# RWKV tiles on one core: the turns of the operands and of the first masked inverse as products with a 64x64 unit matrix

## The chip, the core and the metric

The kernel runs on one core of one Trainium2 chip. The metric is the device time of one execution in microseconds (us). Engines are called PE (TensorE), DVE (VectorE), ACT (ScalarE), POOL (GpSimd) and SP (SyncE, which issues most DMAs); PEld is PE's loading of weights, which overlaps PE's products.

## What is computed

Two layers of a diffusion backbone over 1024 latent tokens and 256 context tokens, width 1024, all in float32. The first layer mixes by pooling and a Fourier transform, the second by windowed attention and by RWKV-7 time mixing; each layer ends in a gated MLP. The change lies in the RWKV mixing alone. Its reference, cut to the scan, run once per direction with 8 heads of 64 channels:

```python
def step(S, xs):
    w_t, kk_t, a_t, k_t, v_t, r_t = xs
    sa = jnp.einsum('bhvk,bhk->bhv', S, kk_t)
    S = S * w_t[:, :, None, :] - sa[..., None] * (kk_t * a_t)[:, :, None, :] + v_t[..., None] * k_t[:, :, None, :]
    y = None if r_t is None else jnp.einsum('bhvk,bhk->bhv', S, r_t)
    return S, y
```

The latent scan of a direction starts from that direction's last context state.

## The kernel before, in words

The program is a row of phases, one after the other: start, pooling and Fourier mixer, first MLP, attention, RWKV (function `rwkv_phase`, from L2252), second MLP. No phase begins before the one ahead of it is over.

**Tiles.** RWKV doesn't step token by token. Tokens are cut into chunks of 64, and a tile is 128 tokens (two chunks) of two heads (128 channels), in both directions at once; there are 4 pairs of heads with 10 tiles each, 40 tiles. Every tile goes through 15 steps, numbered n = 0 to 14. Step 0 turns the operands (L2717 to L2723): seven transposes of 128x128 against the full unit matrix `K.eye` put rw_ar (two directions), rw_beta, rw_kappa (two each) and rw_v token-major into the tile's two PSUM banks; ACT copies them out (rw_az L2931, rw_ts L2933). Step 1 multiplies pairs (L2731); DVE masks them into rw_ts (L3146) and writes the first masked inverse rw_xt (`XT0`, L3150). Step 2 makes the crossed products (L2739), which DVE copies under a mask into rw_m (`M`, L3155). Steps 3 to 12 refine the inverse in five rounds: products with M on PE (L2754, odd steps), DVE's masked copy to rw_px (L3160), squares on PE (L2775, L2782, even steps), ACT's copy to rw_x (`XX`, L2945). Step 3 also turns XT0 with two more 128x128 transposes (L2760) into the shared bank B2, and ACT copies that to rw_x (L2937), where step 4 needs it. Step 13 (L2796) needs the last copy to rw_x of step 12; ACT copies its result to rw_tw (L2955). Step 14 (L2806 to L2821) makes the chunk's matrices, which DVE copies (L3170 to L3177).

**The order.** Time is cut into slots k. A new tile begins every 5 slots (`GAP`), so three tiles are under way: age 0 ("N") in steps 0 to 4, age 1 ("M") in 5 to 9, age 2 ("O") in 10 to 14. In slot k the tile of age 0 does step k modulo 5, that of age 1 the step 5 higher, that of age 2 the step 10 higher. Three tables written out by hand say in which order each engine takes the three tiles and its other work within a slot; an engine never leaves this order, and all waits are on semaphores:

```python
PE_ORDER = ["rMbON", "rbONM", "OrbMN", "OrMbN", "ObrMN",
            "bNOMr", "rNOMb", "OMbNr", "OrbMN", "bOrNM"]
ACT_ORDER = ["qcglkOMNsd", "OkNqcsgldM", "sqNOdMlcgk", "qsgOkdMNlc", "qdlgsckOMN",
             "cMNlgOkqds", "kscldMNOqg", "dsNlkqgOMc", "gksOcNMlqd", "cgkdsNMqOl"]
DVE_ORDER = ["NbOpMf", "bONfpM", "fObMpN", "pOfbNM", "ObNfMp",
             "NbpOMf", "MpONbf", "OMNfbp", "bMONpf", "NbpOMf"]
```

The entry is k modulo 10. On PE, "b" (`background`, bank B1) holds the scan over the chunks and the spread of norms, "r" (`rows`, bank B2) the low-rank products, the sums of squares (slot 1) and the gates. On ACT, "l" and "k" in slot 2 are the second low-rank activations (L2863 to L2867) and the keys (L2891); in slot 3, step 13's copy L2955 is the "O". SP loads the operands of a group of two tiles ahead and waits for `turned` before it loads rw_v again (L2536); POOL raises sums of squares to a power and waits for `b2_read`. `B2_USED` counts the uses of bank B2, XT0's turn among them; every reader and writer of B2 waits by these counts.

Of the kernel before, what the change touches and what calls it, by code (L numbers as in the profile page):

```python
# [2251 lines left out]
def rwkv_phase(K):  # L2252
# [5 lines left out]
    def sems(name, n=NS):  # L2258
        return [K.sem(f"rw_{name}{s}") for s in range(n)]
    turned, tm_out, pairs, masked, xt0_out, crossed, m_out = [sems(n) for n in (  # L2260
        "turned", "tm_out", "pairs", "masked", "xt0_out", "crossed", "m_out")]
    p_done, p_out, sq_done, xt_out, z_done, z_out, w_done, w_out, o_done, o_out, y_out = [sems(n) for n in (
# [42 lines left out]
    def tile_at(k, age):  # L2305

        i = k // GAP - age
        return (i, k % GAP + GAP * age) if 0 <= i < TILES else None
# [65 lines left out]

    def turn_at(k):

        for age in range(NS):
            x = tile_at(k, age)
            if x is not None and x[1] == 3:
                return x  # L2380
        return None

    def side(j, h, d):
# [14 lines left out]
    for k in range(FIRST, LAST):  # L2398
        B1_USED[k] = sum(uses_b1(x) for x in range(FIRST, k))
        B2_USED[k] = sum(uses_b2(x) + (turn_at(x) is not None) for x in range(FIRST, k))  # L2400

# [7 lines left out]

    def b2_rows(k):  # L2410

        return B2_USED[k] + (turn_at(k) is not None)

    def b2_after(k):

        return b2_rows(k) + uses_b2(k)

    def x_read(i):

        return B2_USED[GAP * i + 3] + 1  # L2420

# [56 lines left out]
    def bank(s, b):  # L2478
        return K.ps[:, s // 2, 2 * (s % 2) + b, :]

    def banks(s):
        return K.ps[:, s // 2, 2 * (s % 2):2 * (s % 2) + 2, :]
# [17 lines left out]
    with nc.Block() as engines:  # L2500
# [91 lines left out]
        def _(pe):  # L2592
# [76 lines left out]
            def rows(k):  # L2669
                g, r = prep(k)  # L2670
                if uses_b2(k):
                    pe.wait_ge(b2_read, b2_rows(k))
                    if g is not None and r in LORA:
# [26 lines left out]
            def tile_step(k, age):  # L2700
# [8 lines left out]
                if n == 0:  # L2709
# [5 lines left out]
                    pe.wait_ge(eyes, 1)  # L2715
                    flat = banks(s).rearrange("p b c -> p (b c)")
                    for d in range(2):  # L2717
                        pe.transpose(flat[:, d * P:(d + 1) * P], ar[:, d, 0, :], K.eye[:, :])
                        for kind, src in enumerate((R.beta, R.kappa)):
                            pe.transpose(flat[:, 256 * (1 + kind) + d * P:256 * (1 + kind) + (d + 1) * P],  # L2720
                                         src[:, g % 3, d, tl * P:(tl + 1) * P], K.eye[:, :])
                    mm = pe.transpose(flat[:, 768:896], R.v[:, g % 3, tl * P:(tl + 1) * P], K.eye[:, :])
                    mm.then_inc(turned[s], 1)  # L2723
                elif n == 1:
# [9 lines left out]
                elif n == 2:  # L2734
                    pe.wait_ge(masked[s], turn + 1)
                    pe.wait_ge(xt0_out[s], turn + 1)
                    for d in range(2):
                        for c, hp in both:
                            mm = pe.matmul(bank(s, hp)[HALF[c], d * CL:(d + 1) * CL], ar[HALF[hp], d, 0, HALF[c ^ d]],  # L2739
                                           R.beta[HALF[hp], g % 3, d, toks(c)], start=True, stop=True)  # L2740
                    mm.then_inc(crossed[s], 1)
                elif n < 3 + 2 * LV and n % 2 == 1:
                    j = (n - 3) // 2
                    if j == 0:
                        pe.wait_ge(m_out[s], turn + 1)
                    else:
                        pe.wait_ge(xt_out[s], LV * turn + j)
# [8 lines left out]
                    mm.then_inc(p_done[s], 1)  # L2756
                    if j == 0:
                        pe.wait_ge(b2_read, B2_USED[k])
                        for h in range(2):
                            mm = pe.transpose(B2[:, 256 + h * P:256 + (h + 1) * P],  # L2760
                                              XT0[:, s, 2 * h:2 * h + 2, :].rearrange("p d c -> p (d c)"), K.eye[:, :])
                        mm.then_inc(b2_ready, 1)
                elif n < 3 + 2 * LV:
                    j = (n - 4) // 2
                    if j == 0:
                        pe.wait_ge(b2_read, x_read(i))
                    pe.wait_ge(p_out[s], LV * turn + j + 1)
# [71 lines left out]
        def _(act):  # L2839
# [85 lines left out]
            def tile_step(k, age):  # L2925
# [3 lines left out]
                if n == 0:  # L2929
                    act.wait_ge(turned[s], turn + 1)  # L2930
                    act.copy(AZ[:, s, :, 0:64].rearrange("p (h d) c -> p d h c", d=2),  # L2931
                             b0[:, 0:256].rearrange("p (d h c) -> p d h c", d=2, h=2))
                    act.copy(TS[:, s, 0:10, :].rearrange("p k c -> p (k c)"),  # L2933
                             banks(s).rearrange("p b c -> p (b c)")[:, 256:896]).then_inc(tm_out[s], 1)
                elif n == 3:
                    act.wait_ge(b2_ready, B2_USED[k] + 1)
                    act.copy(XX[:, s, :, 2:4, :].rearrange("p h c x -> p h (c x)"),  # L2937
                             B2[:, 256:512].rearrange("p (h c) -> p h c", h=2)).then_inc(b2_read, 1)
                elif 3 < n < 3 + 2 * LV and n % 2 == 0:
# [434 lines left out]
```

## Time and profile before

| | |
|---|---|
| median of 3 executions (lowest, highest) | 3284.4 us (3283.55, 3288.5) |
| the profiled execution's own time | 3287.3 us |
| its span, first to last instruction | 3285.5 us |
| busy over the span: PE, PEld | 3077.8 us (94%), 2526.8 us (77%) |
| busy over the span: DVE, ACT, POOL | 1620.8 us (49%), 800.0 us (24%), 876.1 us (27%) |
| mean granted TensorE clock | 0.971 of full speed |

A line number such as L2739 is that of the kernel's code. A group of instructions is named by its line, its engine, and output<-inputs by the program's names (ps is PSUM); 128*128 or 64*64 is the part of the PE array that a product takes, 64*64 one quarter. "x16" counts instructions. "idle before <-" gives how long the engine stood still and what ended that; "issue" is standing still with nothing to wait for that the profile shows. Ends of matmuls are modelled, their starts are recorded, so distances are taken from start to start.

### The profile page before, as it was taken

Reading aid. Unit: us, or ns where it says so; the run is one execution under the profiler, and the core shown is the slowest. Engines: PE = TensorE matmul, PEld = TensorE weight load, DVE = VectorE, ACT = ScalarE, POOL = GpSimd, SP = SyncE. Lnnn points to the kernel's source line nnn. Section 1 sums busy time; section 2 is a strip of 40 time slices with the busy share of each in tenths; the row PEclk is TensorE's granted clock in tenths of the full one; section 3 lists DMA queues with packets and bytes.
Section 4 is the critical chain, followed back from the end, with each engine's and each line's share of the span. In section 5 each row is a group of like instructions: output and inputs, shape, how many; then the busy total and the mean of one; then the engine's idle time right before and its main releaser. Section 6 shows DMA issues by size and latency. Waiting matters only on the chain. (4 is left out here: it accounts for less than half of the span.)

```text
span 3285.5 us, 69300 instructions
## 1 busy us (share of the span) xinstructions
PE 3077.8 (94%) x30142; PEld 2526.8 (77%) x30142; DVE 1620.8 (49%) x2532; ACT 800.0 (24%) x1464; POOL 876.1 (27%) x493
## 2 busy tenths in 40 slices
PE   6998999999999999899979788988869999999999
PEld 4655888888888888788867577777758888888887
DVE  5613534545555454702256566777745534343434
ACT  4011221000000000410155566666522210011000
POOL 3212223323322333242211000000024433433342
PEclk9999999999999999999989899999969999999999
DMA  5431011222222221022120111111021111111111
GB/s 230 160 108 45 20 45 59 82 85 88 86 84 90 90 77 45 20 95 87 61 77 12 52 34 29 32 30 33 16 88 39 58 45 45 51 49 47 45 51 71
DMA packets 73333, 210.52 MB, mean 64 GB/s; under 512 B 8417, under 2 KB 26977, under 8 KB 72802
## 3 DMA queue, kind: packets, MB, share of 16 engines
q1 hardware_dynamic: 60242, 157.21, 15.0%
q10 hardware_dynamic: 12816, 49.16, 4.2%
q8 instruction: 231, 3.78, 0.5%
q14 instruction: 44, 0.36, 0.0%
HBM read 185.50 MB, written 20.84 MB: 63 GB/s over the span
## 5 line engine op out<-in xcount | busy, mean ns | idle before, releaser
L155 POOL TENSOR_TENSOR w_hi<-w_raw,zero 128x1024 fp32r<-128x1024 f32 x158 | 302.0, 1912 | 1240.9 <-PE ps L167 800.8
L167 PE MATMUL ps<-u_hi,w_hi 128*128 128x512 f32 (+1 forms) x2232 | 603.8, 370 | 4.6 <-DVE ffn_cv L861 2.2
L167 PE MATMUL ps<-u_lo,w_hi 128*128 128x512 f32 (+1 forms) x2232 | 600.4, 369 | 6.2 <-issue 6.2
L167 PE MATMUL ps<-u_hi,w_lo 128*128 128x512 f32 (+1 forms) x2232 | 599.8, 368 | 0.0
L167 PEld LDWEIGHTS ps<-u_hi,w_hi 128*128 128x128 f32 x2232 | 386.8, 188 | 102.7 <-issue 28.9
L859 DVE SCALAR_TENSOR_TENSOR ffn_cv<-ps,small,ffn_cv 128x1023 f32<-128x1023 f32 (+1 forms) x132 | 134.1, 1016 | 645.6 <-ACT ffn_cv L1278 644.0
L167 PEld LDWEIGHTS ps<-u_lo,w_hi 128*128 128x128 f32 x2232 | 387.1, 188 | 80.1 <-issue 7.2
L167 PEld LDWEIGHTS ps<-u_hi,w_lo 128*128 128x128 f32 x2232 | 387.1, 188 | 73.1
L1278 ACT ACTIVATE ffn_cv<-ps,small 128x1280 f32<-128x1280 f32 (+1 forms) x88 | 107.8, 1225 | 1233.9 <-PE ps L167 1222.4
L158 POOL TENSOR_TENSOR w_lo<-w_raw,w_hi 128x1024 fp32r<-128x1024 f32 x158 | 385.4, 2439 | 12.4
L702 DVE SCALAR_TENSOR_TENSOR h<-ps,mod,h 128x1024 f32<-128x1024 f32 x210 | 206.5, 1012 | 138.8 <-PE ps L1221 138.4
L1221 PE MATMUL ps<-act_hi,w_hi 128*128 128x512 f32 (+1 forms) x800 | 225.1, 375 | 3.2 <-DVE h L702 2.7
L1221 PE MATMUL ps<-act_lo,w_hi 128*128 128x512 f32 (+1 forms) x800 | 221.4, 370 | 0.0
L1221 PE MATMUL ps<-act_hi,w_lo 128*128 128x512 f32 (+1 forms) x800 | 221.3, 370 | 0.0
L1221 PEld LDWEIGHTS ps<-act_hi,w_hi 128*128 128x128 f32 x800 | 138.8, 188 | 38.0 <-DVE h L702 12.4
L1221 PEld LDWEIGHTS ps<-act_lo,w_hi 128*128 128x128 f32 x800 | 140.9, 188 | 27.3
L1221 PEld LDWEIGHTS ps<-act_hi,w_lo 128*128 128x128 f32 x800 | 141.0, 188 | 26.7
L2584 POOL TENSOR_TENSOR rw_inv_k<-rw_ss_k,rw_expo 128x4 f32<-128x4 f32 x20 | 20.2, 1009 | 453.7 <-ACT rw_ss_k L2881 453.7
L861 DVE SCALAR_TENSOR_TENSOR ffn_cv<-ps,small,ffn_cv 128x1023 f32<-128x1023 f32 (+1 forms) x132 | 134.1, 1016 | 12.0 <-DVE ffn_cv L859 6.0
L2945 ACT COPY rw_x<-ps 128x512 f32<-128x512 f32 (+1 forms) x200 | 107.0, 545 | 106.9 <-PE ps L2782 96.4
L859 DVE SCALAR_TENSOR_TENSOR cd_stage<-ps,small,cd_stage 128x1023 f32<-128x1023 f32 (+1 forms) x24 | 21.2, 883 | 181.3 <-ACT cd_stage L970 180.8
L2775 PE MATMUL ps<-rw_px,rw_x 64*64 64x64 f32 x3200 | 99.2, 224 | 9.2 <-DVE rw_px L3160 4.6
(366 smaller groups left out, 4928.4 us busy)
## 6 DMA issues: line engine op xcount, KB each, us to landing
w_raw<-in_ffn SPq DMA_DIRECT2D x132, 512.0 KB, 3.6
ada_tile<-in_ada_rows ACTq DMA_DIRECT2D x64, 512.0 KB, 4.1
ada_ring_s<-in_ada SPq DMA_DIRECT2D x22, 512.0 KB, 3.4
w_raw<-in_cd_in SPq DMA_DIRECT2D x20, 512.0 KB, 3.9
z_scratch<-cd_stage ACTq DMA_DIRECT2D x15, 640.0 KB, 5.4
ada_first<-in_ada SPq DMA_DIRECT2D x16, 512.0 KB, 15.5
h<-in_x SPq DMA_DIRECT2D x8, 640.0 KB, 8.2
ada_ring<-in_ada SPq DMA_DIRECT2D x10, 512.0 KB, 3.5
```

Source lines behind the costliest of these rows:

```text
L155: pool.tensor_tensor(hi, K.raw[:, raw, :], K.zero[:, 0:1].to_broadcast([P, KT * P]), ALU.add).then_inc(self.hi_done, 1)
L158: pool.tensor_tensor(lo, K.raw[:, raw, :], hi, ALU.subtract).then_inc(self.split, 1)
L167: mm = pe.matmul(K.ps[:, slot, c, 0:width], wt[:, s, w], x[:, k, at:at + width], start=start and n == 0, stop=stop and n == 2)
L702: ins = dve.scalar_tensor_tensor(K.h[:, m, at:at + n], bank_cols(K, slot)[:, at:at + n], K.part(layer, part, m, c), K.h[:, m, at:at + n], ...
L859: chain.link(dve.scalar_tensor_tensor(cv[:, at + 1:at + n], psum[:, at:at + n - 1], w0, cv[:, at + 1:at + n], ALU.mult, ALU.add))
L861: last = dve.scalar_tensor_tensor(cv[:, at:at + n - 1], psum[:, at + 1:at + n], w2, cv[:, at:at + n - 1], ALU.mult, ALU.add)
L1221: mm = pe.matmul(o, wt, x[:, par, f, at:at + width], start=f == 0 and n == 0, stop=f == 1 and n == 2)
L1278: act.activation(cv[:, x, 0:n_tok], bank_cols(K, q % 2, cols), ACT.Identity, scale=tap(1, g, q)).then_inc(centre, 1)
L2584: pool.tensor_tensor(R.inv[:, :], R.ss[:, :], R.expo[:, :], ALU.pow).then_inc(inv_done, 1)
L2775: mm = pe.matmul(bank(s, q)[HALF[to], P + h * CL:P + (h + 1) * CL], x, px, start=True, stop=True)
L2945: act.copy(XX[:, s, :, 0:w, :].rearrange("p b u c -> p b (u c)"), banks(s)[:, :, P:P + w * CL]).then_inc(xt_out[s], 1)
```

## The change

Step 0 replaces each of the seven 128x128 transposes by four products of a 64x64 block with the 64x64 unit matrix `K.eye2`, one in each quarter of the array, and lays the results out by head in the two banks; ACT's two copies read that layout. XT0's turn leaves step 3 and the shared bank B2: eight such products join the end of step 2, in the tile's own banks (columns 256 to 383, beside the crossed products). ACT's copy of it (L2937 before) moves from step 3 to step 2, where it waits for `m_out`, the semaphore of DVE's copy L3155, and gets a semaphore of its own, `x0_out`, for which PE's step 3 waits. The counts of B2 no longer hold XT0's turn. The three order tables stay as they are.

```diff
@@ -2257,8 +2257,8 @@
 
     def sems(name, n=NS):
         return [K.sem(f"rw_{name}{s}") for s in range(n)]
-    turned, tm_out, pairs, masked, xt0_out, crossed, m_out = [sems(n) for n in (
-        "turned", "tm_out", "pairs", "masked", "xt0_out", "crossed", "m_out")]
+    turned, tm_out, pairs, masked, xt0_out, crossed, m_out, x0_out = [sems(n) for n in (
+        "turned", "tm_out", "pairs", "masked", "xt0_out", "crossed", "m_out", "x0_out")]
     p_done, p_out, sq_done, xt_out, z_done, z_out, w_done, w_out, o_done, o_out, y_out = [sems(n) for n in (
         "p_done", "p_out", "sq_done", "xt_out", "z_done", "z_out", "w_done", "w_out", "o_done", "o_out", "y_out")]
     kwa_in, r_in, gl_in = [sems(n, 2) for n in ("kwa_in", "r_in", "gl_in")]
@@ -2372,14 +2372,6 @@
     def uses_b1(k):
         return bool(b1_job(k) or [x for x in scans(k) if x[2] < NC - 1 or latent(ORDER[direction(x[0], x[1])][x[2] // 2])])
 
-    def turn_at(k):
-
-        for age in range(NS):
-            x = tile_at(k, age)
-            if x is not None and x[1] == 3:
-                return x
-        return None
-
     def side(j, h, d):
 
         return d ^ h if j % 2 else d
@@ -2397,7 +2389,7 @@
     B1_USED, B2_USED = {}, {}
     for k in range(FIRST, LAST):
         B1_USED[k] = sum(uses_b1(x) for x in range(FIRST, k))
-        B2_USED[k] = sum(uses_b2(x) + (turn_at(x) is not None) for x in range(FIRST, k))
+        B2_USED[k] = sum(uses_b2(x) for x in range(FIRST, k))
 
     def start_slot(which, p):
 
@@ -2407,17 +2399,9 @@
 
         return B1_USED[k] + 1
 
-    def b2_rows(k):
-
-        return B2_USED[k] + (turn_at(k) is not None)
-
     def b2_after(k):
 
-        return b2_rows(k) + uses_b2(k)
-
-    def x_read(i):
-
-        return B2_USED[GAP * i + 3] + 1
+        return B2_USED[k] + uses_b2(k)
 
     def lora_before(k):
 
@@ -2669,7 +2653,7 @@
             def rows(k):
                 g, r = prep(k)
                 if uses_b2(k):
-                    pe.wait_ge(b2_read, b2_rows(k))
+                    pe.wait_ge(b2_read, B2_USED[k])
                     if g is not None and r in LORA:
                         way = LORA.index(r)
                         pe.wait_ge(kwa_in[g % 2], 32 * (g // 2 + 1))
@@ -2713,14 +2697,16 @@
                     pe.wait_ge(be_done, g + 1)
                     pe.wait_ge(v_in[g % 3], 16 * (g // 3 + 1))
                     pe.wait_ge(eyes, 1)
-                    flat = banks(s).rearrange("p b c -> p (b c)")
+                    def turn(x, src):
+                        for c, hp in both:
+                            mm = pe.matmul(bank(s, hp)[HALF[c], x * CL:(x + 1) * CL], src(hp, c), K.eye2[HALF[hp], :],
+                                           start=True, stop=True)
+                        return mm
                     for d in range(2):
-                        pe.transpose(flat[:, d * P:(d + 1) * P], ar[:, d, 0, :], K.eye[:, :])
-                        for kind, src in enumerate((R.beta, R.kappa)):
-                            pe.transpose(flat[:, 256 * (1 + kind) + d * P:256 * (1 + kind) + (d + 1) * P],
-                                         src[:, g % 3, d, tl * P:(tl + 1) * P], K.eye[:, :])
-                    mm = pe.transpose(flat[:, 768:896], R.v[:, g % 3, tl * P:(tl + 1) * P], K.eye[:, :])
-                    mm.then_inc(turned[s], 1)
+                        turn(d, lambda hp, c: ar[HALF[hp], d, 0, HALF[c]])
+                        turn(2 + d, lambda hp, c: R.beta[HALF[hp], g % 3, d, toks(c)])
+                        turn(4 + d, lambda hp, c: R.kappa[HALF[hp], g % 3, d, toks(c)])
+                    turn(6, lambda hp, c: R.v[HALF[hp], g % 3, toks(c)]).then_inc(turned[s], 1)
                 elif n == 1:
                     pe.wait_ge(tm_out[s], turn + 1)
                     for kind, src in enumerate((R.beta, R.kappa)):
@@ -2738,11 +2724,16 @@
                         for c, hp in both:
                             mm = pe.matmul(bank(s, hp)[HALF[c], d * CL:(d + 1) * CL], ar[HALF[hp], d, 0, HALF[c ^ d]],
                                            R.beta[HALF[hp], g % 3, d, toks(c)], start=True, stop=True)
+                    for h in range(2):
+                        for c, d in both:
+                            mm = pe.matmul(bank(s, c)[HALF[d], 256 + h * CL:256 + (h + 1) * CL],
+                                           XT0[HALF[c], s, 2 * h + d, :], K.eye2[HALF[c], :], start=True, stop=True)
                     mm.then_inc(crossed[s], 1)
                 elif n < 3 + 2 * LV and n % 2 == 1:
                     j = (n - 3) // 2
                     if j == 0:
                         pe.wait_ge(m_out[s], turn + 1)
+                        pe.wait_ge(x0_out[s], turn + 1)
                     else:
                         pe.wait_ge(xt_out[s], LV * turn + j)
                     if n == ZSTEP + 1:
@@ -2754,16 +2745,8 @@
                                 mm = pe.matmul(bank(s, c)[HALF[side(j, h, d)], h * CL:(h + 1) * CL],
                                                M[HALF[c], s, 2 * h + d, :], xt, start=True, stop=True)
                     mm.then_inc(p_done[s], 1)
-                    if j == 0:
-                        pe.wait_ge(b2_read, B2_USED[k])
-                        for h in range(2):
-                            mm = pe.transpose(B2[:, 256 + h * P:256 + (h + 1) * P],
-                                              XT0[:, s, 2 * h:2 * h + 2, :].rearrange("p d c -> p (d c)"), K.eye[:, :])
-                        mm.then_inc(b2_ready, 1)
                 elif n < 3 + 2 * LV:
                     j = (n - 4) // 2
-                    if j == 0:
-                        pe.wait_ge(b2_read, x_read(i))
                     pe.wait_ge(p_out[s], LV * turn + j + 1)
                     def operands(h, d, c):
                         q = side(j, h, d)
@@ -2928,14 +2911,14 @@
                 b0, b1 = bank(s, 0), bank(s, 1)
                 if n == 0:
                     act.wait_ge(turned[s], turn + 1)
-                    act.copy(AZ[:, s, :, 0:64].rearrange("p (h d) c -> p d h c", d=2),
-                             b0[:, 0:256].rearrange("p (d h c) -> p d h c", d=2, h=2))
-                    act.copy(TS[:, s, 0:10, :].rearrange("p k c -> p (k c)"),
-                             banks(s).rearrange("p b c -> p (b c)")[:, 256:896]).then_inc(tm_out[s], 1)
-                elif n == 3:
-                    act.wait_ge(b2_ready, B2_USED[k] + 1)
-                    act.copy(XX[:, s, :, 2:4, :].rearrange("p h c x -> p h (c x)"),
-                             B2[:, 256:512].rearrange("p (h c) -> p h c", h=2)).then_inc(b2_read, 1)
+                    act.copy(AZ[:, s, :, 0:64].rearrange("p (h d) c -> p h d c", d=2),
+                             banks(s)[:, :, 0:128].rearrange("p h (d c) -> p h d c", d=2))
+                    act.copy(TS[:, s, 0:10, :].rearrange("p (k h) c -> p h k c", h=2),
+                             banks(s)[:, :, 128:448].rearrange("p h (k c) -> p h k c", c=CL)).then_inc(tm_out[s], 1)
+                elif n == 2:
+                    act.wait_ge(m_out[s], turn + 1)
+                    act.copy(XX[:, s, :, 2:4, :].rearrange("p h c x -> p c h x"),
+                             banks(s)[:, :, 256:384].rearrange("p c (h x) -> p c h x", h=2)).then_inc(x0_out[s], 1)
                 elif 3 < n < 3 + 2 * LV and n % 2 == 0:
                     j = (n - 4) // 2
                     act.wait_ge(sq_done[s], LV * turn + j + 1)
```

## Rows read from the trace of the kernel before

**Rows 1.** stretch; its us; busy PE, PEld, DVE, ACT, POOL; clock; DMA; GB/s

```profile
1886.00:2378.00 492.00, 438.21 (x16057) 376.23 (x16050) 352.11 (x922) 304.11 (x734) 28.91 (x29) 0.99 0.10 29
```

**Rows 2.** two lines: count, min/median/max ns, first and last start in us

```profile
L2722 PE MATMUL ps<-eye,rw_v x40: 272/273/421, 1876.8 to 2383.1; 128*128 128x128 f32 x40
...
L2739 PE MATMUL ps<-rw_beta,rw_ar x640: 212/218/267, 1881.8 to 2387.9; 64*64 64x64 f32 x160
```

**Rows 3.** whom PE waited for there: us in total, times, longest

```profile
PE ps L2754 <- issue: 8.5, 12, 1.3
PE ps L2739 <- DVE rw_xt L3150: 6.4, 14, 0.6
...
PE ps L2775 <- DVE rw_px L3160: 2.8, 7, 0.5
...
PE ps L2754 <- ACT rw_x L2945: 2.7, 8, 0.7
...
PE ps L2731 <- ACT rw_ts L2933: 1.8, 7, 0.4
```

**Rows 4.** DMA queues in that stretch (packets, MB, share of 16 engines)

```profile
q8 instruction: 127, 2.08, 1.8%
```

**Rows 5.** the view of rows 1, between ends of PE's issue idles

```profile
2107.63:2111.36 3.73, 2.88 (x127) 2.51 (x127) 3.18 (x7) 3.19 (x8) 0.00 (x0) 1.00 0.02 4
2111.36:2115.16 3.80, 3.19 (x126) 2.69 (x127) 2.89 (x12) 2.51 (x7) 0.00 (x0) 1.00 0.02 4
2138.10:2141.92 3.82, 3.03 (x127) 2.65 (x126) 2.89 (x10) 2.27 (x7) 0.00 (x0) 1.00 0.02 4
```

**Rows 6.** timeline of PE around a step 0

```profile
2116.13 0.33 PE L2718 MATMUL ps<-eye,rw_ar 128*128 128x128 f32 x1
...
2116.84 0.27 PE L2722 MATMUL ps<-eye,rw_v 128*128 128x128 f32 x1
2117.05 0.46 PE L2775 MATMUL ps<-rw_px,rw_x 64*64 64x64 f32 x16
2117.33 0.41 PE L2782 MATMUL ps<-rw_x,rw_px 64*64 64x64 f32 x16
2117.56 0.41 PE L2754 MATMUL ps<-rw_x,rw_m 64*64 64x64 f32 x16
```

**Rows 7.** timeline of PE over slots 7 to 9

```profile
2121.62 0.46 PE L2739 MATMUL ps<-rw_beta,rw_ar 64*64 64x64 f32 x16 [0.47 <-DVE rw_xt L3150]
2121.87 0.65 PE L2796 MATMUL ps<-rw_az,rw_x 64*64 64x128 f32 x16
...
2123.37 0.43 PE L2754 MATMUL ps<-rw_xt,rw_m 64*64 64x64 f32 x16
2123.73 0.44 PE L2760 MATMUL ps<-eye,rw_xt 128*128 128x128 f32 x2
2124.10 0.43 PE L2603 MATMUL ps<-rw_Y,ones 64*64 64x256 f32 x2
```

**Rows 8.** timeline of DVE, slot 7

```profile
2122.35 0.43 DVE L3155 COPY_PREDICATED rw_m<-rw_mask,ps 128x256 f32<-128x256 uint32 x1
```

**Rows 9.** ACT in the stretch of full flow, by line

```profile
L2937 ACT COPY rw_x<-ps 128x256 f32<-128x256 f32 x38 | 14.2, 372 | 33.9 <-PE ps L2760 33.4
```

**Rows 10.** timeline of ACT, slot 7

```profile
2120.84 0.37 ACT L2945 COPY rw_x<-ps 128x256 f32<-128x256 f32 x1 [0.21 <-PE ps L2775]
```

**Rows 11.** timeline of DVE, slot 2

```profile
2109.09 0.42 DVE L3155 COPY_PREDICATED rw_m<-rw_mask,ps 128x256 f32<-128x256 uint32 x1
```

**Rows 12.** timeline of PE, slots 2 and 3

```profile
2107.82 0.22 PE L2739 MATMUL ps<-rw_beta,rw_ar 64*64 64x64 f32 x1
...
2108.05 0.27 PE L2796 MATMUL ps<-rw_az,rw_x 64*64 64x128 f32 x1
```

**Rows 13.** timeline of ACT, slot 2

```profile
2107.16 0.49 ACT L2863 ACTIVATE rw_sg<-ps,rw_der 128x256 f32<-128x256 f32 x1
...
2108.36 0.80 ACT L2891 ACTIVATE rw_km<-rw_ta,rw_der 128x512 f32<-128x512 f32 x1
```

## The prediction

> **What bounds the kernel now.** The phases run one after another, so what the RWKV phase gains or loses reaches the end undiminished. I read the stretch of full flow first, by the view of busy time [rows 1]: in 492 us PE is busy 438.2 us (89%), DVE 72%, ACT 62%, at a clock of 0.99. The first and last v-turn [rows 2] lie 2383.1 - 1876.8 = 506.3 us apart for 39 steps: 12.98 us a tile, so the stretch holds 492 / 12.98 = 37.9 tiles. PE is the bound, but not by its products alone. It stands still 53.8 us, 1.42 a tile. By the view of waits [rows 3], DVE and ACT account for 6.4 + 2.8 + 2.7 + 1.8 = 13.7 us and some smaller waits for about 2. The other 38 us, 1.0 a tile, are "issue": PE had nothing to wait for that the profile shows.
>
> I take these for waits on its own code. The instruction queue moved 127 packets, 2.08 MB, in the stretch [rows 4]: 16.4 KB each. PE and PEld ran 16057 + 16050 = 32107 instructions in it [rows 1]: 253 per packet, 847 a tile, 3.35 packets a tile. And from the end of one issue idle to the end of a later one [rows 5] there lie 254, 253 and 253 instructions and 3.73, 3.80 and 3.82 us, though PE was busy for only 2.88 to 3.19 us of each. So a packet takes about 3.78 us to come, whatever PE needs for it; 3.35 x 3.78 = 12.7 us of the 12.98 are covered by that. PE's own share, products and waits on engines, is 12.98 - 1.0 = 12.0 us a tile.
>
> **The change, part by part (per tile).**
>
> *Instructions.* A 64x64 float32 product is two records: L2739 calls 8 a tile, 320 in all, and [rows 2] count 640. A transpose is one: L2722 calls 40 and counts 40. Each record has a weight load beside it. Step 0 goes from 7 x 2 = 14 instructions to 28 x 4 = 112, XT0's turn from 2 x 2 = 4 to 8 x 4 = 32: 126 more, 126 / 253 = 0.50 packet. At 3.78 us that is 1.9 us where supply binds, nothing where PE is later than its code anyway.
>
> *PE's time for them.* Step 0 took from 2116.13 to 2117.05 [rows 6], 0.92 us with both changes of array form (seven at about 0.1 apart, the rest lost at the edges). Sixteen quarter records take 2117.56 - 2117.33 = 0.23 us, 0.0144 each, so 56 take 0.81. XT0's turn, from 2123.73 to 2124.10, took 0.37, and 2123.73 - 2123.37 = 0.36 instead of 0.23 passed before it, 0.13 lost [rows 7]: 0.50 becomes 0.23. Together 0.38 less; in every second tile the sums of squares, which use the whole array, follow step 0, so one change of form stays, and I take 0.3 less. Bounds: nothing and 0.4.
>
> *The new wait on ACT.* ACT's copy of XT0's turn now stands in step 2, waiting for `m_out`. In slots 2 and 7 ACT's table has "N" ahead of "O": behind the waiting copy stands the last copy to rw_x (L2945, step 12), which until now had nothing ahead of it to wait for, and for which PE's step 13 (L2796) waits. In PE's tables step 13 opens slot 3 and slot 8, and the crossed products end slot 2 and (but for an empty "r") slot 7. So PE must now stand until DVE has copied M, ACT has copied XT0's turn, and ACT has copied rw_x. Before, L2796 began right behind L2739.
> - Slot 7: M's copy ends at 2122.35 + 0.43 = 2122.78 [rows 8]; two copies at 0.37 [rows 9, 10] end at 2123.52. L2796 began at 2121.87 [rows 7], and would with XT0's 0.23 ahead of it at 2122.10: 1.42 us idle.
> - Slot 2: M's copy, behind a scan in DVE's order, ends at 2109.09 + 0.42 = 2109.51 [rows 11], the copies at 2110.25. L2796 began at 2108.05 [rows 12], 2108.28 with XT0's turn: 1.97 us.
>
> The mean is 1.7 us, for the 38 tiles whose step 13 meets another tile's step 2; hand-overs between engines are left out. The copy itself is only moved: 128x256 at 0.372 us in either step [rows 9]. Its new layout, and that of ACT's two copies of step 0, has no row; L2937 and L2945, laid out differently, both take 0.37, so I take no cost. The ends are nothing and one more 0.37 us for the copy in the new chain, 38 x 0.37 = 14 us.
>
> *Behind it on ACT.* In slot 2 the second low-rank activations and the keys come after "O"; they ran from 2107.16 to 2108.36 + 0.80 = 2109.16 [rows 13], 2.0 us beside PE's work, and will now stand between rw_x and ACT's copy of step 13. PE has a round of "M", a scan and step 3 to do before step 14 asks for that copy, so I take nothing; the other end is those 2.0 us less the 0.6 or so that step 13 itself takes, in every second tile: 0.7 a tile.
>
> *Edits at nothing.* The waits for B2 that go: none of them is among PE's larger waits [rows 3]; at most 1 us in all. No DMA is added or moved; SP waits for `turned` as before, POOL for a renumbered count. DVE's reads keep their columns. The clock stood at 0.99 with idle pieces of up to 1.3 us [rows 1, 3]; I take it to stay.
>
> **The sum.** PE's own 12.0 - 0.3 + 1.7 = 13.4 us a tile; code 3.35 + 0.50 = 3.85 packets at 3.78 = 14.55 us. If packets could pile up while PE waits, the larger would hold: 14.55, 1.57 more than now. But the stretch of 3.80 us in [rows 5] follows straight on that of 3.73, each ending in an idle, and on average 492 / 127 = 3.87 us pass per packet, little over the least: idles and full stretches alternate, so one packet ahead is what I can see. Then a packet that holds the new wait takes its share of PE's own time, 11.7 / 3.85 = 3.04, plus 1.7 = 4.74 us, and the other 2.85 take 3.78: 10.77 + 4.74 = 15.5, 2.5 more. Between 1.57 and 2.5 I take 2.4, near the end that [rows 5] speak for, since some of the present waits on DVE and ACT go. 38 x 2.4 = 91 us. On the profiled execution that is 3287.3 + 91 = 3378 us; against the median of the three runs, 2.9 us lower, **3375 us**. By itself this case spans 3350 to 3400.
>
> **Rivals.**
> 1. *Only the new wait counts.* If the issue idles aren't set by the count of instructions, the 126 cost nothing: 1.7 - 0.3 = 1.4 a tile, 53 us, 3337 us; if packets do pile up, 1.57 x 38 = 60 us, 3344 us. Against it: three stretches of the same count and time [rows 5]. For it: PE is busy 89% [rows 1], and some 3.9 us between packets could follow PE rather than lead it. The Trainium skill (Runtime: NRT & Kernel Launch, Instruction fetch mechanics) says that code comes in blocks of 256 instructions, the next while one runs, and that the cost of crossing a block is mostly hidden. By that rule this rival holds. The trace agrees on the block's size, 253 counted, and not on the hiding, 1.0 us a tile. Taken together 3341 us, chance 0.22.
> 2. *Wait and code add up*, the wait falling where supply isn't what holds PE: 1.4 + 1.9 = 3.3 a tile, 125 us, 3409 us; with ACT's later work fully exposed 0.7 more, 3436 us. Against it: a packet that holds the wait needn't wait for the next one too. Chance 0.15.
> 3. *Faster.* Only fewer changes of array form count: 40 x 0.3 = 12 us, 3284.4 - 12 = 3272 us. Place: the edges of step 0 and of XT0's turn [rows 6, 7]. It decides only if ACT's copy of rw_x goes out before `m_out`, and supply doesn't bind. Against it: M's copy ends 0.9 us (slot 7) and 1.5 us (slot 2) after L2796's start of before, in a fixed order. Chance 0.05.
> 4. *Nothing to see*: the gain of 12 us meets a wait that the present idles swallow. The four idles on engines total 13.7 us [rows 3], the new wait 38 x 1.7 = 65. Chance 0.03.
>
> **Numbers.** The forecast has 0.55. A measurement can tell 0.2%, about 6.6 us, from no change; faster by more is rival 3 alone, 0.05; the same is rival 4, 0.03; slower is the rest, 0.92. The range reaches down below rival 1's 3337 to 3333 and up to 3415, which takes in the layout's 14 us on top of 3400 and the lower end of rival 2; rivals 3 and 4 and the rest of rival 2 stay outside, under 0.2.
>
> **What the profile after would show.** Right: a wait of 1.4 to 2 us at step 13 for ACT's rw_x, some 38 times; a new wait of ACT for M's copy; about 40 x 0.5 = 20 more packets than the 127 of the same work; 15.4 us from turn to turn; sixteen quarter records still in 0.23 us. Supply wrong: the stretches of 253 instructions shorten below 3.7 us, or issue idle falls in total while the period grows by the wait only. The forecast is wrong altogether if step 13 still follows the crossed products without a gap.

## The result, and the profile after

The changed kernel takes 3378.4 us (median of four runs, 3373.1 to 3385.0) against 3284.0 before (four runs, 3278.5 to 3288.5): a ratio of 1.0289, 95% interval 1.0265 to 1.0314, so **about 95 us slower**. The forecast was 3375. The profiled execution took 3385.0 us, its span 3383.0.

The stretch of full flow, in the view of busy time with the columns of [rows 1]. The changed kernel needs 577 us for what took 492:

```profile
1900.00:2477.00 577.00, 463.17 (x18490) 404.29 (x18486) 354.95 (x919) 305.62 (x732) 28.88 (x29) 0.95 0.09 25
```

DVE and ACT are as busy as before, 355 and 306 us, with the same number of instructions. PE has 18490 + 18486 instructions instead of 32107, and stands still for 577 - 463 = 114 us instead of 54. The granted clock is 0.95 instead of 0.99.

The instruction queue (packets, MB, share of 16 engines): of the changed kernel in that stretch, of the changed kernel over the whole span, and of the kernel before over the whole span:

```profile
q8 instruction: 146, 2.39, 1.7%
```

```profile
q8 instruction: 251, 4.11, 0.5%
```

```profile
q8 instruction: 231, 3.78, 0.5%
```

The new turn of v, by the view of one source line, which answers to [rows 2]:

```profile
L2702 PE MATMUL ps<-eye,rw_v x320: 213/218/311, 1886.9 to 2480.7; 64*64 64x64 f32 x160
```

The instruction queue moved 251 packets instead of 231, 20 more. From the first v-turn to the last 593.8 us pass, 39 tiles: 15.23 us a tile against 12.98, 2.25 more. Times 40 tiles that is 90 us, nearly all of the loss. The two profiled spans lie 97.5 us apart: behind the last v-turn they are equal, 902 us each, and ahead of the first another 10.1 us lie in phases that the change doesn't touch. Over all kernels of this document the first v-turn starts between 1874.8 and 1886.9 us, so those 10 us are no part of the change.

Whom PE waited for in that stretch (total us, times, longest), as in [rows 3]:

```profile
PE ps L2779 <- ACT rw_x L2928: 50.7, 37, 1.7
PE ps L2702 <- issue: 11.9, 13, 1.4
PE ps L2758 <- issue: 9.4, 17, 1.8
PE ps L2789 <- ACT rw_tw L2938: 6.6, 14, 0.8
PE ps L2725 <- DVE rw_xt L3133: 5.4, 14, 0.6
```

Lines have moved up by some 17: L2779 is step 13, L2725 the crossed products, L2729 XT0's turn, L2758 a step of squares, L2789 step 14. The first row is the new wait, 37 times, 1.37 us on average. The waits for "issue" come to 39.1 us in the whole list, about as before (34.9 by the same sum), although 51 us of new waiting stand beside them. The row of L2789 was not there before.

The wait itself, in the timelines of PE, of DVE and of ACT over slots 2 and 3 (start, length, engine, line, and in brackets the idle time before it and what ended it):

```profile
2127.12 0.44 PE L2725 MATMUL ps<-rw_beta,rw_ar 64*64 64x64 f32 x16
2127.35 0.44 PE L2729 MATMUL ps<-eye,rw_xt 64*64 64x64 f32 x16
2129.48 0.67 PE L2779 MATMUL ps<-rw_az,rw_x 64*64 64x128 f32 x16 [1.68 <-ACT rw_x L2928]
...
2131.84 0.45 PE L2789 MATMUL ps<-rw_ts,rw_tw 64*64 64x128 f32 x8 [0.31 <-ACT rw_tw L2938]
```

```profile
2128.33 0.41 DVE L3138 COPY_PREDICATED rw_m<-rw_mask,ps 128x256 f32<-128x256 uint32 x1
```

```profile
2128.78 0.37 ACT L2920 COPY rw_x<-ps 128x256 f32<-128x256 f32 x1 [2.23 <-DVE rw_m L3138]
2129.05 0.38 ACT L2928 COPY rw_x<-ps 128x256 f32<-128x256 f32 x1
2129.31 0.49 ACT L2846 ACTIVATE rw_sg<-ps,rw_der 128x256 f32<-128x256 f32 x1
...
2130.52 0.80 ACT L2874 ACTIVATE rw_km<-rw_ta,rw_der 128x512 f32<-128x512 f32 x1
2131.23 0.56 ACT L2938 COPY rw_tw<-ps 128x512 f32<-128x512 f32 x1
```

PE has sent its quarter products and stands; DVE's copy of M ends at 2128.74; only then ACT copies XT0's turn (L2920) and behind it rw_x (L2928), at whose end step 13 starts. ACT's low-rank activations and keys, pushed back by the same wait, then hold up its copy for step 14 (L2938), and PE stands a second time, 0.31 us.

ACT in the stretch by line (busy us, mean ns | idle before, and what ended it):

```profile
L2920 ACT COPY rw_x<-ps 128x256 f32<-128x256 f32 x38 | 14.2, 373 | 82.7 <-DVE rw_m L3138 82.7
L2914 ACT COPY rw_az<-ps 128x256 f32<-128x256 f32 x37 | 13.8, 374 | 26.8 <-PE ps L2702 26.5
L2916 ACT COPY rw_ts<-ps 128x640 f32<-128x640 f32 x38 | 26.6, 699 | 0.0
```

The new layouts cost the copies nothing: XT0's takes 373 ns against 372 in [rows 9], and the two of step 0 take 374 and 699 ns against 374 and 702 before.

### The profile page after: what moved, and what is told of

The parts are those of the page before. It is cut to its first block and busy times, and to the rows that moved or that the text cites. A ratio compares the mean times of both kernels' runs of the same rounds, so it can differ in the third digit from the quotient of the medians.

```text
span 3383.0 us, 74340 instructions
## 1 busy us (share of the span) xinstructions
PE 3107.2 (92%) x32662; PEld 2558.0 (76%) x32662; DVE 1624.7 (48%) x2532; ACT 802.3 (24%) x1464; POOL 874.9 (26%) x493
## 5 line engine op out<-in xcount | busy, mean ns | idle before, releaser
L2928 ACT COPY rw_x<-ps 128x512 f32<-128x512 f32 (+1 forms) x200 | 108.8, 544 | 143.9 <-PE ps L2765 113.6
L2758 PE MATMUL ps<-rw_px,rw_x 64*64 64x64 f32 x3200 | 107.8, 231 | 17.2 <-issue 10.8
L3143 DVE TENSOR_TENSOR rw_px<-ps,rw_level 128x256 f32<-128x256 f32 x200 | 84.1, 421 | 52.6 <-PE ps L2745 51.9
```

The costliest lines, as they stand in the source:

```text
L2758: mm = pe.matmul(bank(s, q)[HALF[to], P + h * CL:P + (h + 1) * CL], x, px, start=True, stop=True)
L2928: act.copy(XX[:, s, :, 0:w, :].rearrange("p b u c -> p b (u c)"), banks(s)[:, :, P:P + w * CL]).then_inc(xt_out[s], 1)
L3143: dve.tensor_tensor(PX[:, s].rearrange("p (b h) c -> p b h c", b=2), banks(s)[:, :, 0:128].rearrange("p b (h c) -> p b h c", h=2), R.level ...
```

## The experiments

The theory: the phase runs at the pace at which PE's code comes, so 20 more packets cost 20 times a packet's time wherever PE doesn't wait, and the new wait at step 13 adds a part of its own length. Against it stand: the wait alone (the code is hidden), the sum of both in full, the fallen clock, and a fixed time of PE for each instruction, which would also cost in proportion to their number. In the table "over" is (ratio - 1) x 3284 us, from all executions; the period is from first v-turn to last over 39 tiles, from the profiled execution alone, and leaves the other phases out; packets are the page's over the span, and "added" is PE instructions a tile.

| kernel | added | packets | ratio, 95% interval | over, us | period, us |
|---|---|---|---|---|---|
| before | 0 | 231 | | | 12.98 |
| changed | 126 | 251 | 1.0289 (1.0265 to 1.0314) | 95 | 15.23 |
| swap | 126 | 251 | 1.0233 (1.0200 to 1.0266) | 76 | 14.86 |
| late | 126 | 251 | 1.0212 (1.0193 to 1.0232) | 70 | 14.78 |
| fill | 126 and filler | 252 | 1.0257 (1.0243 to 1.0271) | 84 | 15.06 |
| step0 | 98 | 247 | 1.0162 (1.0130 to 1.0194) | 53 | 14.29 |
| xt0 | 28 | 236 | 1.0144 (1.0128 to 1.0160) | 47 | 13.99 |
| xt0_swap | 28 | 236 | 1.0076 (1.0061 to 1.0092) | 25 | 13.41 |
| xt0_late | 28 | 236 | 1.0057 (1.0038 to 1.0075) | 19 | 13.43 |
| count | 128 | 251 | 1.0237 (1.0204 to 1.0270) | 78 | 14.89 |
| count_half | 64 | 241 | 1.0121 (1.0098 to 1.0144) | 40 | 13.91 |
| wide | 16 | 234 | 1.0061 (1.0040 to 1.0082) | 20 | 13.47 |
| lean | -8, in most tiles -12 | 229 | 0.9997 (0.9985 to 1.0009) | -1 | 12.95 |
| kr_sum | -16 in 32 tiles | 229 | 0.9989 (0.9976 to 1.0003) | -4 | 12.94 |

**swap: the whole change without the wait.** ACT copies rw_x ahead of XT0's turn.

```diff
-  ACT_ORDER = [... "sqNOdMlcgk", ... "dsNlkqgOMc", ...]
+  ACT_ORDER = [... "sqONdMlcgk", ... "dslkqgONMc", ...]
```

> The changed kernel with ACT's order altered in slots 2 and 7 alone, so that the copy to rw_x of the oldest tile (O) goes out ahead of the new copy of XT0's turn (N). Same instructions on every engine, no wait of step 13 behind the masked copy. Theory A (code supply at 3.78 us per 253 instructions, and the new wait partly on top): the wait for rw_x at step 13 falls from 50.7 us to under 8; 251 packets remain; 3.85 packets a tile hold the period at 14.6 to 14.9 us against 12.98 before and 15.2 changed, so 1.6 to 1.9 us x 40 = 65 to 75 us over the kernel before, about 3355. Theory B (only the new wait counts, instructions are free): back to the kernel before or 12 us under it, 3272 to 3284. Theory C (the half-speed pieces of the clock carry the loss): the clock returns to 0.99 in the RWKV stretch and the time falls by some 25 us or more, to 3350; this is told from A by the issue idle, which A wants to grow from 39 to over 60 us.

Measured: 1.0233, 76 us. The view of busy time, and PE's largest waits, of swap:

```profile
1894.00:2459.00 565.00, 453.43 (x18565) 395.75 (x18557) 356.99 (x923) 307.49 (x734) 28.89 (x29) 0.98 0.09 26
```

```profile
PE ps L2758 <- issue: 19.9, 23, 2.1
PE ps L2789 <- ACT rw_tw L2938: 13.3, 18, 1.8
PE ps L2745 <- issue: 9.9, 12, 1.8
```

The wait at step 13 is gone from the list, and four fifths of the loss stay. The idle time has gone over to "issue": 81.3 us in all, twice the 39.1 of the changed kernel. The stretch again takes 146 packets, 565 / 146 = 3.87 us each. That the wait alone counts is ruled out here.

**count: the instructions without the turns.** The kernel before, with 32 one-column products (128 instructions) ahead of step 3; their results go to columns that nobody reads.

```diff
+                    if n == 3:
+                        for x in range(8):
+                            for c, hp in both:
+                                pe.matmul(bank(s, hp)[HALF[c], 384 + x:385 + x], ar[HALF[hp], 0, 0, HALF[c]],
+                                          K.eye2[HALF[hp], 0:1], start=True, stop=True)
```

> The kernel before with 32 products of one column more per tile in step 3 (128 instructions), written to columns that nobody reads; no copy, wait or layout altered. Theory A: 128 / 253 = 0.51 packet x 3.78 = 1.9 us a tile, 60 to 76 us more, 3345 to 3360, and 20 packets more. If PE's time for the 64 records is what counts and code is free: 64 x 0.0144 = 0.9 us a tile at most, 37 us, 3321, and less where PE waits anyway.

Measured: 1.0237, 78 us, just above the 60 to 76 expected, and 20 more packets. Busy time of count in full flow:

```profile
1893.00:2462.00 569.00, 495.87 (x18573) 432.29 (x18573) 356.00 (x923) 304.59 (x737) 28.91 (x29) 0.95 0.09 26
```

No turn is changed and no wait added, and the time is that of swap within 2 us: 569 / 146 = 3.90 us a packet. PE is busy 42 us longer here than in swap, at a clock of 0.95 instead of 0.98, and the time doesn't show it. So the number of instructions sets the pace, not the work in them; whether by packets or one by one, the run of late tells below.

**step0: the larger part alone.** The kernel before with step 0 in quarters and ACT's two copies of it in the new layout; XT0's turn stays in step 3 and B2.

```diff
-                        pe.transpose(flat[:, d * P:(d + 1) * P], ar[:, d, 0, :], K.eye[:, :])
+                        turn(d, lambda hp, c: ar[HALF[hp], d, 0, HALF[c]])
...
```

> The kernel before with step 0's turns alone made in quarters (98 instructions more a tile, PE time about the same, no new wait, XT0's turn as before in the shared bank). Theory A: 98 / 253 = 0.39 packet x 3.78 = 1.46 us a tile where supply binds, 45 to 60 us in all, 3330 to 3344, with issue idle up by that much and 15 packets more. Theory B: 0 to 4 us faster than before, since instructions are free and edges of array form are saved.

Measured: 1.0162, 53 us, for 16 more packets. "Issue" holds 78.1 us of PE's idle time in its stretch, the waits for other engines 9.2. With xt0's 47 below it makes 100, against 95 for the whole, and by the periods 1.31 + 1.01 = 2.32 against 2.25 us a tile: the two parts add up, within the intervals.

**wide: few instructions, much work.** The kernel before with four full products in step 0: 16 instructions, some 0.9 us of PE's time a tile, 36 us in all.

```diff
+                    for x in range(4):
+                        mm = pe.matmul(flat[:, 896:1024], K.eye[:, :], K.eye[:, :], start=True, stop=True)
                     mm.then_inc(turned[s], 1)
```

> The kernel before with four full-array products of 128 columns more per tile in step 0 (8 records of about 0.11 us: 0.9 us of PE time, but only 16 instructions), written to columns that nobody reads. It is the counterpart of the run with 128 short instructions: the same PE time or more with an eighth of the code. Theory A: 16 / 253 = 0.06 packet x 3.78 = 0.24 us a tile plus a part of the 0.9 us, since a packet's stretch of 3.78 us has room: 10 to 25 us more, 3294 to 3310. If PE's time counts and code is free: 0.9 x 40 = 36 us, 3320, the same as the run with many short ones or more.

Measured: 1.0061, 20 us; "issue" falls to 25.4 us. Three packets more account for 3 x 3.87 = 12 of the 20, so little of the 36 us shows.

**xt0 and xt0_swap: the smaller part, with the wait and without.** The changed kernel with step 0 back as transposes (the reverse of step0's edit); xt0_swap has swap's order of ACT besides.

> The changed kernel with step 0 put back to its seven transposes, so that of the change only XT0's turn in the tile's own banks is left: 28 instructions more a tile than before, and the new wait of step 13 as in the whole change. Theory A: own time 12.0 - 0.3 + 1.4 = 13.1 us a tile, code 3.46 packets x 3.8 = 13.1; the packet with the wait takes 3.4 + 1.4 = 4.8, the other 2.46 some 3.85: 14.3, 1.3 more than before, 45 to 50 us, 3329 to 3335. If instead the wait costs here only what it cost in the whole change beyond the reordered one (95 - 76 = 19 us) and the 28 instructions 17 us, 36 us, 3320. Packets: 4 to 5 more than the 231.

> The same with ACT's order altered in slots 2 and 7 as in the earlier reordered run, so that only the 28 instructions and the saved changes of array form are left. Theory A: 0.11 packet x 3.87 = 0.43 us a tile, up to 17 us more, less what the saved array time gives where supply doesn't bind: 5 to 17 us, 3290 to 3301. If instructions were free: 10 us faster, 3274.

Measured: 1.0144, 47 us, and 1.0076, 25 us. PE's waits in xt0:

```profile
PE ps L2777 <- ACT rw_x L2926: 50.7, 37, 1.7
PE ps L2787 <- ACT rw_tw L2936: 7.6, 17, 0.8
```

The same 50.7 us at step 13, but the whole kernel loses only 47 us, of which 5 packets make 19. "Issue" has fallen to 13.2 us from the 34.9 of before: the code that used to be late comes while PE stands at step 13. By the ratio xt0_swap missed the 5 to 17 us expected; by the period it loses (13.41 - 12.98) x 39 = 17 us. PE waits 13.0 us for rw_tw there (17 times, and 18 times in swap): with XT0's copy behind rw_x, ACT's later work and step 14's copy can still be held up by M. The next order takes up that wait.

**late and xt0_late: ACT's copy of XT0's turn at the end of the slot**, behind the activations and the keys too, and still ahead of the copy for step 14, which comes in the next slot.

```diff
-  ACT_ORDER = [... "sqNOdMlcgk", ... "dsNlkqgOMc", ...]
+  ACT_ORDER = [... "sqOdMlcgkN", ... "dslkqgOMcN", ...]
```

> The whole change with ACT's copy of XT0's turn put last in slots 2 and 7, behind rw_x and also behind the second low-rank activations and the keys. Theory A: against the reordered run (copy behind rw_x alone, 76 us over the kernel before) the waits of step 14 for rw_tw go too, but supply holds the period: 251 packets at 3.87 us, 68 to 76 us over the kernel before, ratio 1.020 to 1.023. If waits on ACT were what is left of the loss, the ratio falls under 1.015.

> XT0's turn alone moved (28 instructions more a tile), with ACT's copy of it last in slots 2 and 7. Its earlier order cost 25 us over the kernel before, of which 13 us were waits of step 14 for ACT's rw_tw and 17 us the five packets more, by theory A. So now 10 to 17 us, ratio 1.003 to 1.005, with those waits under 3 us. If the 28 instructions cost nothing: faster than before.

Measured: 1.0212, 70 us, and 1.0057, 19 us. Busy time of late, and its largest wait:

```profile
1884.00:2448.00 564.00, 446.80 (x18553) 391.46 (x18557) 357.12 (x923) 308.75 (x737) 28.88 (x29) 0.99 0.09 26
```

```profile
PE ps L2758 <- issue: 19.6, 25, 2.1
```

In late, waits for other engines come to 12.2 us, no more than in the kernel before; "issue" holds 103.0, and the clock is at 0.99. What is left of the loss is code: 20 packets at 564 / 146 = 3.86 us are 77 us against 70 measured (63 to 76 by the interval), and 5 packets 19 us against 19, just above the 10 to 17 expected. The waits for rw_tw have left the list in both, but what they cost isn't shown: the steps from swap to late (76 to 70) and from xt0_swap to xt0_late (25 to 19) are each within their intervals, and the periods hardly move (14.86 to 14.78, and 13.41 to 13.43).

The idles of late also tell what they wait for. Two of its pieces between ends of issue idles, as in [rows 5]:

```profile
2110.48:2114.28 3.80, 3.14 (x126) 2.76 (x126) 3.03 (x10) 3.16 (x9) 0.00 (x0) 1.00 0.02 4
2114.28:2118.13 3.85, 2.82 (x127) 2.44 (x128) 2.78 (x7) 1.55 (x3) 0.00 (x0) 1.00 0.09 20
```

They hold 252 and 255 instructions. Over the whole stretch 105 pieces lie between the ends of issue idles of 0.3 us or more, and each of them holds a whole multiple of 254 instructions to within 4. The 77 that hold it once take 3.45 to 4.39 us, 3.85 on average. A fixed time for each instruction would not put the idles at these counts, and in [rows 6] sixteen products with their sixteen weight loads pass in 0.23 us, 7 ns each, half of 3.86 us / 254 = 15 ns. So PE waits for packets, and the pace is theirs.

**count_half: half of count's products** (range(4) in place of range(8), 64 instructions). If the kernel before had code to spare, the first half should cost less than the second.

> The kernel before with 16 products of one column per tile (64 instructions) in place of the 32 of the earlier run, which cost 78 us. Theory A with supply as the bound from the first instruction on: half, 38 us, 10 packets more, ratio 1.011 to 1.013. If there is still room before supply binds (PE's own work a good part of the bound), less than half: ratio under 1.009.

Measured: 1.0121, 40 us, against 78 for all. Half the instructions, half the loss: none of them was free.

**fill: the clock.** The changed kernel with filler in one of the two waits: three products of 256 columns into a scratch half of B2, ahead of step 13 in every second tile.

```diff
+                    if k % 10 == 8:
+                        pe.wait_ge(b2_read, B2_USED[k])
+                        for x in range(3):
+                            pe.matmul(B2[:, 256:512], K.eye[:, :], R.mask[:, 0:2, :, :] ..., start=True, stop=True)
```

> The changed kernel with three full-array products of 256 columns (12 instructions, some 1.3 us) put on PE ahead of step 13's wait in slot 8, that is for every second tile, into a part of the shared bank that nobody reads: PE works through the time in which it would wait. If the half-speed pieces of the clock cost anything that matters, the granted clock in the RWKV stretch rises from 0.95 and the time falls by 8 us or more from 3378. If code supply hides them (theory A) the time stays within 5 us of 3378, or grows by up to 4 us for 6 instructions a tile.

Measured: 1.0257, 84 us. The stretch of fill:

```profile
1898.00:2470.00 572.00, 475.79 (x18582) 410.66 (x18578) 354.81 (x920) 306.60 (x733) 28.88 (x29) 0.98 0.09 26
```

The clock is at 0.98 again, and the time is 11 us under the changed kernel's 95 with intervals that overlap (1.0243 to 1.0271, and 1.0265 to 1.0314). So the clock's own share is small beside the loss, at most some 23 of the 95 us by the ends of the intervals. It is not told from nothing: the 8 us that were to mark a cost of the clock lie inside that spread.

**lean and kr_sum: fewer instructions than before.** If added code costs in full, code taken away might pay. lean makes the low-rank products whole-width (two for four) and the head sums one product with a block-diagonal tile of ones, 448 instructions fewer in all; kr_sum lets DVE add the two directions' rw_ts rows, so that step 14 of the latent tiles multiplies by V once, 512 fewer.

```diff
-                        for part, side in ((0, 0), (1, 1), (0, 1), (1, 0)):
+                        for part in range(2):
...
-                for q in SIDE:
-                    mm = pe.matmul(B1[q, 256:512], K.ones[q, 0:64], x[q, :], start=True, stop=True)
+                return pe.matmul(B1[:, 256:512], R.hd[:, :], x, start=True, stop=True)
```

```diff
+                elif n == 6 and latent(t):
+                    dve.wait_ge(masked[s], turn + 1)
+                    dve.tensor_tensor(TS[:, s, KR:KR + 2, :], TS[:, s, KR:KR + 2, :], TS[:, s, KR + 2:KR + 4, :], ALU.add)
```

> The kernel before with fewer PE instructions for the same results: the low-rank products take 64x128 weights, two in place of four 64x64 ones (8 instructions less, 40 times), and the head sums one full-array product with a block-diagonal matrix of ones in place of two halves (4 less, 32 times): 448 instructions less, 1.8 packets. PE's array time is the same or a little more (more changes of array form). Theory A: 1.8 x 3.87 = 7 us faster, 0.2%, if supply binds there; if PE's time is the bound, the same or up to 10 us slower.

> The kernel before with the two directions' masked rw_ts blocks for the readout added once by DVE (128 columns, some 0.3 us, in step 6, where DVE has nothing for that tile) so that step 14 makes four products less in the 32 latent tiles: 512 PE instructions less (2 packets) and 0.06 to 0.1 us less of PE's array time a tile, with no other array form brought in. Theory A: 2 x 3.87 = 8 us faster, ratio 0.9965 to 0.9985, if DVE hides its sum. If DVE (72% busy) doesn't hide it: 32 x 0.3 = 10 us dearer, the same as before or slower.

Measured: 0.9997 and 0.9989, neither told from no change, though 2 packets fewer would be worth some 8 us: lean shows less than was expected of it, and kr_sum's interval only just reaches down to those 8 us. The stretch of lean:

```profile
1883.00:2375.00 492.00, 444.63 (x15854) 377.71 (x15852) 353.88 (x919) 305.66 (x735) 28.88 (x29) 1.00 0.10 29
```

It has some 200 products and 200 weight loads fewer than [rows 1] in the same 492 us, and PE is busy 6.4 us longer. That whole-width products put more changes of array form between the quarters is the likely reason, not tried by itself. In kr_sum PE waits 4.6 us for DVE at the squares (L2775) instead of 2.8 and 7.6 at the crossed products instead of 6.4; xt0_swap, without DVE's new sum (283 ns), has 5.5 and 7.4, so this isn't shown to come from the sum. In both a packet takes longer than the 3.87 us of before: 492 / 125 = 3.94 in lean, 491 / 125 = 3.93 in kr_sum. That PE's own work, just below the code's pace, holds them up is argued, not shown. No version here beats the kernel before.

## Why the prediction was right, step by step

*Instructions* held: 126 a tile, 20 more packets, counted 251 against 231. *Supply as the bound* held, and was the doubtful point: swap, late, step0, count and count_half all lose nearly in proportion to their instructions, and late's idles stand at whole packets. The time of a packet was mis-sized. I took 3.78 us from three short stretches [rows 5], though the average of 3.87 stood in the same working; a packet takes 3.86 to 3.90 us on average in late, swap and count, where little else is waited for. So code alone added 14.8 - 13.0 = 1.8 us a tile in late, where the sum had 1.57.

*The new wait* held in place, count and size: slot 2's start-to-start idle was forecast at 1.97 us, and is 2129.48 - 2127.58 = 1.90, with 0.23 us for the sixteen quarter products. Slot 7's was forecast at 1.42, and is 2080.55 - 2079.13 = 1.42 here:

```profile
2078.90 0.41 PE L2729 MATMUL ps<-eye,rw_xt 64*64 64x64 f32 x16
2080.55 0.67 PE L2779 MATMUL ps<-rw_az,rw_x 64*64 64x128 f32 x16 [1.24 <-ACT rw_x L2928]
```

The profile's own mean of 1.37 counts from the modelled end of the last product, some 0.2 later; the two make some 1.6 us against the 1.7 forecast. *What the wait adds to the code* was mis-sized the other way. The working that let only the packet with the wait in it run over gave 2.5 - 1.57, and I took 2.4, so 0.83 us a tile; the changed kernel stands 15.23 - 14.8 = 0.4 above late. By the medians the wait costs 95 - 70 = 25 us in the whole and 47 - 19 = 28 in the smaller part, by the periods 18 and 22, of the 51 us of waiting seen. So about half of the wait, by the periods more, is made up by code that comes meanwhile, more than the one packet ahead that I allowed would give. Two pieces of the changed kernel between ends of issue idles show both cases, the first with the wait of the timelines above:

```profile
2122.26:2137.57 15.31, 12.55 (x506) 11.30 (x506) 10.57 (x28) 9.53 (x24) 1.98 (x2) 1.00 0.02 5
2137.57:2149.93 12.36, 9.51 (x381) 8.23 (x381) 8.43 (x26) 4.55 (x11) 0.00 (x0) 1.00 0.23 68
```

The first, 1012 instructions or four packets, takes 3.83 us a packet although PE waits 1.68, 0.31 and 0.16 us for other engines in it: these waits cost nothing there. The second, three packets with 2.53 us of such waits, takes 4.12 a packet. How many packets can lie ready is argued, not shown; and between the changed kernel and late the clock differs too, 0.95 and 0.99, which it hardly does between xt0 and xt0_late (0.98 and 0.99). The two errors, 0.2 to 0.3 a tile too little and 0.4 too much, nearly cancel, and 15.4 us forecast became 15.23. That 3375 came out 3 us from the measured 3378 is luck: it is closer than its terms.

*Behind it on ACT*, taken at nothing, was wrong in kind: step 14 waits for rw_tw 6.6 us in the changed kernel, in every second or third tile, and 13 us in swap. It is small, its price isn't shown, and it lay inside the other end that was given, 0.7 a tile. *The clock*, taken to stay at 0.99, fell to 0.95; count against swap shows no time that comes from it, and fill leaves at most some 23 us. *The layout* and *the dropped waits for B2* at nothing: the unchanged times of the copies bear the first out; the second was not tried alone. *PE's time for the turns*, 0.3 us a tile saved, couldn't be read by itself, since PE doesn't set the pace.

Rival 1 fell with swap and count. The Trainium skill (Runtime: NRT & Kernel Launch, Instruction fetch mechanics), which has the crossing of a code block mostly hidden, doesn't hold for this stream: count and count_half pay in full for each packet. Rival 2, both in full, fell with the ratio, 95 us against 125. Rival 3 needed ACT's copy out of the way and supply not to bind; late met the first, and still lost 70 us. Rival 4 fell with the ratio.

Open: why a packet takes 3.8 to 3.9 us, and how much code can gather ahead of PE during a wait; the runs bound the second only by the share of the wait that was lost.

## What to carry to other kernels

Where PE runs hundreds of tiny instructions, count instructions, and divide the stretch by the instruction queue's packets: if that quotient is the same over runs with different work, the number of instructions is the bound, and a change that splits one instruction into eight costs its code however quick each piece is. "Issue" idle that comes back at whole packets of instructions says the same beforehand, and tells it from a price for each instruction. In an engine with a hand-written order, a moved step that gets a wait must be put behind everything that others want from that engine in the slot: ACT's order alone was worth some 25 of the 95 us.

## What the runs showed of the hardware that was not expected

- Adding PE code costs from the smallest number tried (28 a tile: 19 us in xt0_late, 64: 40 us, 128: 78 us), but taking 448 or 512 instructions away in all gave nothing that the runs can tell.
- About half of a wait on another engine can be free where code is late: 50.7 us of waiting at step 13 cost xt0 28 us against xt0_late (22 by the periods), and "issue" is 13.2 us there against 62.7.
- The granted clock followed neither PE's busy share nor its idle pieces: 0.95 in count with PE busy 496 of 569 us and 0.95 in the changed kernel with 463 of 577, but 0.99 in late with 447 of 564 and 1.00 in wide with 466 of 510. PE's longest single idles there are 2.0, 1.8 and 2.1 us in count, the changed kernel and late. A mean of 0.95 lies between the chip's two levels, 2.4 GHz for most of the stretch and 1.2 GHz for the rest. What makes it leave the upper one stays open here, and in count the drop cost no time that can be seen.
